# Key and value weights of layer 1 requested during layer 0's output projection, in a two-layer encoder kernel on eight cores

## The chip, the cores and the metric

The kernel runs as one program on the 8 cores of one Trainium2 chip. Each core has its own TensorE (PE), VectorE (DVE), ScalarE (ACT), GpSimd (POOL) and SyncE (SP) and 16 DMA engines. The metric is the device time in microseconds (us) of the slowest core, as the median of several runs. Each core computes 32 of the 256 tokens of the output; there is no exchange between cores, so all of them read all weights.

## What is computed

Two layers over 256 tokens of width 2048, all in float32. The parts that matter here:

```
h = x
h = h + diff_attention(rms_norm(h, a_norm), a_w_qkv, ..., a_w_o, rel_bias, 0)       # layer 0
h = h + peer(rms_norm(h, ffn_norm[0]), peer_w_query[0], sub_keys[0], u[0], v[0])
k_sh, v_sh = shared_kv(h, kv_norm, kv_w, kv_k_norm)
h = h + sliding_window_attention(rms_norm(h, b_norm), k_sh, v_sh, b_w_q, ..., b_w_o) # layer 1
h = h + peer(rms_norm(h, ffn_norm[1]), peer_w_query[1], sub_keys[1], u[1], v[1])

def peer(xt):                            # per token
    q = (xt @ w_query).reshape(8 heads, 2 halves, 128)
    experts, gates = the 16 best of 128 x 128 product keys, per head
    a = gelu(sum_d u[experts] * xt)
    return sum over 128 experts of (g * a) * v[experts]
```

`kv_w` is 2048 x 512 in float32, 4 MB.

## The kernel before

**Stages.** A core projects and attends for the 128 tokens of its window in layer 0: query, key and value weights (`qkv`, 48 MB), the output projection (`o0`, 16 MB) and the query projection of the experts (`pq0`, 16 MB). Then come layer 0's expert rows: 128 slots per token, each with a row of `u0` and one of `v0`, gathered for 128 tokens at once, so 256 gathers of 1 MB. Then layer 1: `kv` (4 MB) for the 128 tokens, and for the core's own 32 tokens `bq`, `o1` and `pq1` (16 MB each), and at last 32 slots with 64 gathers.

**Units and places.** Everything from the memory of the chip comes in units of 1 MB, 128 partitions x 2048 floats. `RING_ORDER` lists them in the order of use. In the weight stages of layer 0 they go round the 8 places of `raw` (`RING`). From the first expert row on there are 15 places (`WIDE`): the 8 of `raw`, 3 of `wide_w` (where the split weights `whi` and `wlo` lay) and 4 of `wide_h` (where `hT`, the turned tokens of layer 0, lay). A unit may be requested when the unit that had its place before has been used (`PREVIOUS`, `freed`, `wait_free`).

**Queues.** SP requests the weights in order (line 1284): it waits for the place, issues the DMA, goes to the next. POOL requests the expert rows in order (`experts_pool`, line 1181), with `u` of slot k ahead of `v` of slot k - 4, and a few small tensors: `g_row` (line 1338) and `g_last` (line 1341) ahead of layer 0's rows, and `subk` (line 1344) behind them. A DMA that has been issued sits in its queue until the DMA engines come to it.

**Who uses what.** A `u` unit is multiplied and summed by DVE (line 1197), a `v` unit by 8 recorded matmuls on PE (line 1249). `kv` is 4 units with 8 recorded matmuls each (line 477), after h is complete (line 1255) and has been turned (lines 963, 967). `bq`, `o1`, `pq1` are used a unit at a time by `own_unit_pe` (line 953). The first expert row of layer 1 can be asked for once the scores of the first half of `pq1` are in and DVE has chosen (`idx`, line 1151).

**Layer 0's output projection.** Its 16 units are used in the order of `pieces_order`: 8 plain units first, whose rows stand in the program's `oT`, then 8 that are split in a high and a low part by ACT (line 420) and DVE (line 427). The relative-bias rows (`bias_sb`) are read a last time by 8 matmuls of `own_biases` (line 737), at piece 12 of 32. The turned tokens of rows 0 to 1023 (the first two units of `hT`) are last read by the last `qkv` piece, since those of `o0` and `pq0` have their own plain copies.

Of the kernel before, what the change touches and what calls it, by code (L numbers as in the profile page):

```python
# [26 lines left out]
P = 128  # L27
# [3 lines left out]
NB = 512  # L31
QUARTERS = D // NB
# [3 lines left out]
KVH = 4  # L36
# [18 lines left out]
RING, WIDE = 8, 15  # L55
UNIT = 2048
PIECE = UNIT // 2
SPLITS = 3
# [66 lines left out]

RING_ORDER, PIECE0, GROUP0, GROUPS, RING_AT = [], {}, {}, dict(WEIGHTS), {}
OWN0 = {name: n * OWN_UNITS for n, name in enumerate(OWN_WEIGHTS)}
_piece = _group = 0


def _ring(name, i):
    RING_AT[name, i] = len(RING_ORDER)
    RING_ORDER.append((name, i))


def _ring_experts(layer):
# [4 lines left out]
for _name, _n in WEIGHTS:  # L141
    PIECE0[_name], GROUP0[_name] = _piece, _group
    for _i in range(_n * PIECES // 2):
        _ring(_name, _i)
    _piece += _n * PIECES
    _group += _n
    if _name == "pq0":
        _ring_experts(0)
# [14 lines left out]
def by_queue(name):  # L163

    return name in PIECE0 or name in OWN0


FIRST_WIDE = RING_AT["u0", 0]
PLACE, PREVIOUS, LANDING, _seen, _last = [], [], [], {}, {}
for _unit, (_name, _) in enumerate(RING_ORDER):  # L170
    _place = _unit % RING
    if _unit >= FIRST_WIDE:
        _place = (_unit - FIRST_WIDE) % WIDE
        if _place < RING:
            _place = (FIRST_WIDE + _place) % RING
    _at = _place, by_queue(_name)
    _seen[_at] = _seen.get(_at, 0) + 1
    PLACE.append(_place)
    LANDING.append(_seen[_at])
    PREVIOUS.append(_last.get(_place))  # L180
    _last[_place] = _unit
# [36 lines left out]
def build(nc, d):  # L218
    ctx = ExitStack()
    with ctx:  # L220
        def sb(name, shape, dt=F32, c=ctx):
            return c.enter_context(nc.sbuf_tensor(name, shape, dt))

        def sem(name):
            return ctx.enter_context(nc.semaphore(name))
# [79 lines left out]
        with ExitStack() as c:  # L305
            peer0 = selection_buffers("_0", PICKED[0], SLOTS[0], c)
            xT = sb("xT", [P, 2 * 4, P], c=c)
            g_last = sb("g_last", [P, NB], c=c)
        with ExitStack() as c:
            h_own = sb("h_own", [P, NB], c=c)  # L310
            xs = sb("xs", [P, NB], c=c)
            own_sum = sb("own_sum", [P, 1], c=c)
            kvT = sb("kvT", [P, KC, P], c=c)
            bqT = sb("bqT", [P, KC, OWN], c=c)
            o1T = sb("o1T", [P, KC, OWN], c=c)
            pq1T = sb("pq1T", [P, 4, COPIES, OWN], c=c)
            with ExitStack() as c2:
                k1 = sb("k1", [P, KVH * HD], c=c2)
                k1d = sb("k1d", [P, KVH, 2, HD], c=c2)
                v1 = sb("v1", [P, KVH * HD], c=c2)  # L320
                piece1 = sb("piece1", [P, NB], c=c2)
                squares1 = sb("squares1", [P, NB], c=c2)
                qT1 = sb("qT1", [P, KVH, 4, OWN], c=c2)
                kT1 = sb("kT1", [P, KVH, P], c=c2)
                s1 = sb("s1", [P, 2, KVH, P], c=c2)
                pT1 = sb("pT1", [P, 2, KVH, P], c=c2)
            with ExitStack() as c2:
                peer1 = selection_buffers("_1", PICKED[1], SLOTS[1], c2)
# [3 lines left out]

        landed = {True: [sem(f"weights_landed{k}") for k in range(WIDE)], False: [sem(f"rows_landed{k}") for k in range(WIDE)]}
        x_in = [sem(f"x_in{c}") for c in range(QUARTERS)]
        start_in, consts, subk_in, rel_in = map(sem, ("start_in", "consts", "subk_in", "rel_in"))
        far_in, g_in, kv_turned, kv_op = map(sem, ("far_in", "g_in", "kv_turned", "kv_op"))
# [3 lines left out]
        hi_done, lo_done, consumed, evac = map(sem, ("hi_done", "lo_done", "consumed", "evac"))  # L342

        sq_ready, ms_ready, root_ready, xg_ready, turned, ht_hi, ht_lo = map(
            sem, ("sq_ready", "ms_ready", "root_ready", "xg_ready", "turned", "ht_hi", "ht_lo"))
# [8 lines left out]
        own_bias, bias1_ready = sem("own_bias"), sem("bias1_ready")  # L354
        scored1, s1_min, p1_ready, p1_normed, p1_turned, pt1_ready, pv1_done, o1_op = map(
            sem, ("scored1", "s1_min", "p1_ready", "p1_normed", "p1_turned", "pt1_ready", "pv1_done", "o1_op"))
        h_ready, own_picked, own_ready, inverse_ready, inverse_picked = map(
            sem, ("h_ready", "own_picked", "own_ready", "inverse_ready", "inverse_picked"))
# [15 lines left out]
        def freed(unit):  # L374

            name, i = RING_ORDER[unit]
            if name in PIECE0:
                n = 2 * i + 1
                if (name, n) in SPLIT_NO:
                    return lo_done, SPLIT_NO[name, n] + 1  # L380
                return consumed, PIECE0[name] + n + 1
            if name in OWN0:
                return own_used, OWN0[name] + i + 1
            return (u_done if name[0] == "u" else v_done), SLOT0[int(name[1])] + i + 1
# [650 lines left out]
        def pq1_take_dve(v, half):  # L1035
            v.wait_ge(own_used, OWN0["pq1"] + (half + 1) * HALF_UNITS)
            nc.vector.tensor_scalar(peer1["pqr"][:, half, 0:HALF], ps[:, PQ1_BANKS[half], 0:HALF], rstd[:, N_PQ1:N_PQ1 + 1], None,
# [137 lines left out]
        def experts_pool(g, layer):  # L1175
            for kind, k in experts_order(SLOTS[layer]):
                unit = RING_AT[kind + str(layer), k]
                if kind == "u" and k % TOPK == 0:
                    g.wait_ge(idx_ready, PICKED[0] * layer + k // TOPK + 1)
                wait_free(g, unit)  # L1180
                g.indirect_dma_start(place(unit), None, d[kind + str(layer)],  # L1181
                                     bass.IndirectOffsetOnAxis(ap=peers[layer]["idx"][:, k:k + 1], axis=0)).then_inc(landing(unit), 16)
# [82 lines left out]
        S_WINDOW, S_FAR, S_O0, S_PQ0 = range(4)  # L1265
# [25 lines left out]
        def _(g):  # L1291
# [14 lines left out]
            n = MAPS // KVH  # L1306
# [29 lines left out]
            g.wait_ge(xg_ready, QUARTERS * (S_O0 + 1))  # L1336
            g.dma_start(copies[:, :], d["copies"]).then_inc(copies_in, 16)
            g.dma_start(g_row[:, :], d["g_ffn0"].to_broadcast([P, D])).then_inc(g_in, 16)
            g.wait_ge(xg_ready, QUARTERS * (S_PQ0 + 1))
            for q in range(QUARTERS):  # L1340
                g.dma_start(g_last[quadrant(q), :], quarter(d["g_ffn1"], q).to_broadcast([OWN, NB])).then_inc(g_last_in, 16)
            experts_pool(g, 0)
            g.wait_ge(psc_done, 4)
            g.dma_start(subk[:, :, :], d["subk"][1]).then_inc(subk_in, 16)
            experts_pool(g, 1)
# [93 lines left out]
        def _(v):  # L1439
# [120 lines left out]
            def query_own():  # L1560
# [3 lines left out]
                piece_scale(v, link, K1)  # L1564
                v.wait_ge(own_used, OWN0["bq"] + OWN_UNITS)
                scaled(piece1[:, :], ps[:, BQ_BANK, :], N_OWN).then_inc(q1_taken, 1)
# [283 lines left out]
```

## Time and profile before

| | us |
|---|---|
| median of 3 runs | 1564.78 (1564.14 to 1571.75) |
| the profiled execution, time | 1567.93 |
| its span, slowest core (core 5) | 1566.0 |
| spans of the eight cores | 1551.2 to 1566.0 |
| DMA: moved by core 5, mean rate | 485.20 MB, 310 GB/s |
| PE, DVE, POOL, ACT busy | 1085.4, 727.1, 471.3, 335.9 |

The span runs from the first to the last instruction of core 5. The 1.9 us between it and the time lie outside all that the trace shows. Stages on core 5, by their first instructions: `qkv` to 294, `o0` to 354, `pq0` to 414, expert rows of layer 0 to 1230, `kv` to 1250, the rest of layer 1's weights to 1346, its expert rows to the end.

### The profile page before, as it was taken

What the parts mean: (1) busy time and instruction counts of PE and PEld (TensorE: products, weight loads), DVE (VectorE), ACT (ScalarE), POOL (GpSimd) and SP (SyncE); (2) the same over time, 40 slices, a digit from 0 to 9 for tenths busy, and PEclk for the clock granted to TensorE, in tenths of its full rate; (3) what the DMA queues carried; (4) which work ended last, traced back from release to release, by engine and by line L of the source; (5) the groups of instructions that cost most, each with busy time, mean ns of one, the idle gap of its engine ahead of it and who ended that gap; (6) DMA issues with size and microseconds to landing.
All of it is one profiled execution on the core that took longest, in us unless ns stands there. A gap on an engine that the chain in (4) does not pass through costs nothing.

```text
span 1566.0 us, 10148 instructions; the slowest of 8 cores (1551.2 to 1566.0 us)
## 1 busy us (share of the span) xinstructions
PE 1085.4 (69%) x3558; PEld 535.4 (34%) x3558; DVE 727.1 (46%) x1188; ACT 335.9 (21%) x657; POOL 471.3 (30%) x383
## 2 busy tenths in 40 slices
PE   4989999999687666766766776666656876522333
PEld 3777788665332222222222222222212421200000
DVE  4667686366864454454443333343321220363332
ACT  3647667354210101101010000000000120110000
POOL 2131120000584344344344434344410000272320
PEclk9999999999898999899998899999987986555555
DMA  9985675488999999999999999999999799999998
GB/s 272 288 278 198 207 230 180 163 293 305 313 338 344 331 342 335 343 343 334 345 332 343 337 338 344 333 344 335 344 334 341 255 333 345 316 339 340 340 340 280
DMA packets 68881, 485.20 MB, mean 310 GB/s; under 512 B 8304, under 2 KB 8496, under 8 KB 10592
## 3 DMA queue, kind: packets, MB, share of 16 engines
q0 software_dynamic: 48768, 343.72, 65.3%
q1 hardware_dynamic: 20064, 140.85, 26.6%
q8 instruction: 28, 0.46, 0.1%
q14 instruction: 21, 0.17, 0.0%
HBM read 483.49 MB, written 1.05 MB: 309 GB/s over the span
## 4 chain that ended last, share of the span: by engine, by line
DMA 56%; PE 29%; POOL 5%; DVE 3%; issue 2%; ACT 2%; another core or an unknown queue 2%; SPq 0%; POOLq 0%; DVEq 0%; ACTq 0%
DMA raw<-in_v,idx 20%; DMA wide_h<-in_v,idx 14%; DMA wide_w<-in_v,idx 13%; PE ps L1249 7%; PE ps L489 5%; PE ps L491 5%; PE ps L490 5%; PE ps L477 3%; DMA wide_w<-in_u,idx 3%; POOL raw L1181 2%; DMA raw<-in_qkv 2%; DMA raw<-in_pq 2%; DMA raw<-in_o 2%; POOL wide_h L1181 1%
## 5 line engine op out<-in xcount | busy, mean ns | idle before, releaser
L1249 PE MATMUL ps<-raw,diag 128*128 128x512 f32 (+1 forms) x664 | 313.9, 751 | 210.7 <-DMA raw<-in_v,idx 168.7
L1197 DVE CUSTOM_DVE_ANT_0 raw<-raw,xg 128x2048 f32<-128x2048 f32 x86 | 197.1, 2291 | 290.1 <-DMA raw<-in_u,idx 290.1
L1249 PEld LDWEIGHTS ps<-raw,diag 128*128 128x128 f32 (+1 forms) x664 | 114.2, 201 | 409.5 <-issue 341.6
L1249 PE MATMUL ps<-wide_h,diag 128*128 128x512 f32 (+1 forms) x352 | 166.9, 745 | 116.1 <-DMA wide_h<-in_v,idx 92.6
L1181 POOL DMA_INDIRECT raw<-in_u,idx x86 | 140.0, 1628 | 232.2 <-PE ps L1249 193.4
L427 DVE TENSOR_TENSOR wlo<-raw,whi 128x1024 fp32r<-128x1024 f32 x128 | 165.0, 1292 | 90.3 <-ACT whi L420 89.7
L1249 PE MATMUL ps<-wide_w,diag 128*128 128x512 f32 (+1 forms) x264 | 125.6, 788 | 78.1 <-DMA wide_w<-in_v,idx 70.0
L489 PE MATMUL ps<-whi,hT 128*128 128x512 f32 x384 | 163.6, 426 | 20.0 <-DVE wlo L427 17.9
L420 ACT ACTIVATE whi<-raw 128x1024 fp32r<-128x1024 f32 x128 | 133.8, 1057 | 95.3 <-PE ps L491 87.0
L1197 DVE CUSTOM_DVE_ANT_0 wide_h<-wide_h,xg 128x2048 f32<-128x2048 f32 x41 | 94.0, 2292 | 129.6 <-DMA wide_h<-in_u,idx 129.6
L491 PE MATMUL ps<-whi,hT 128*128 128x512 f32 x384 | 152.5, 397 | 0.0
L490 PE MATMUL ps<-wlo,hT 128*128 128x512 f32 x384 | 152.0, 396 | 0.0
L1230 ACT ACTIVATE ga<-ua,rstd 128x4 f32<-128x4 f32 x40 | 12.0, 299 | 633.4 <-DVE ua L1197 633.4
L1181 POOL DMA_INDIRECT wide_w<-in_u,idx x33 | 47.5, 1439 | 296.3 <-DVE idx L1151 209.4
L1249 PEld LDWEIGHTS ps<-wide_h,diag 128*128 128x128 f32 (+1 forms) x352 | 61.0, 201 | 220.5 <-issue 174.8
L1197 DVE CUSTOM_DVE_ANT_0 wide_w<-wide_w,xg 128x2048 f32<-128x2048 f32 x33 | 75.6, 2292 | 118.6 <-DMA wide_w<-in_u,idx 118.6
L1249 PEld LDWEIGHTS ps<-wide_w,diag 128*128 128x128 f32 (+1 forms) x264 | 44.8, 204 | 158.5 <-issue 135.9
L1181 POOL DMA_INDIRECT wide_h<-in_u,idx x41 | 67.6, 1648 | 101.5 <-PE ps L1249 99.6
L1181 POOL DMA_INDIRECT raw<-in_v,idx x83 | 84.6, 1019 | 44.5 <-issue 19.4
L489 PEld LDWEIGHTS ps<-whi,hT 128*128 128x128 f32 x384 | 73.6, 192 | 46.8 <-DVE wlo L427 18.2
L1224 ACT ACTIVATE diag<-ident,w 128x128 f32<-128x128 f32 x128 | 41.3, 391 | 181.2 <-DVE w L1190 163.3
L490 PEld LDWEIGHTS ps<-wlo,hT 128*128 128x128 f32 x384 | 73.9, 192 | 16.6 <-issue 3.4
(247 smaller groups left out, 952.9 us busy)
## 6 DMA issues: line engine op xcount, KB each, us to landing
raw<-in_qkv SPq DMA_DIRECT2D x48, 1024.0 KB, 12.1
raw<-in_o SPq DMA_DIRECT2D x25, 1024.0 KB, 5.2
raw<-in_pq SPq DMA_DIRECT2D x25, 1024.0 KB, 10.9
raw<-in_bq SPq DMA_DIRECT2D x9, 1024.0 KB, 7.2
bias_sb<-bias_rows POOLq DMA_DIRECT2D x32, 128.0 KB, 9.0
raw<-in_kv SPq DMA_DIRECT2D x4, 1024.0 KB, 16.8
wide_h<-in_bq SPq DMA_DIRECT2D x4, 1024.0 KB, 15.6
wide_h<-in_o SPq DMA_DIRECT2D x4, 1024.0 KB, 25.6
```

What stands on the lines that cost most here:

```text
L420: nc.scalar.activation(whi[:, s % SPLITS, :], piece_raw(name, n), ACT.Copy).then_inc(hi_done, 1)
L427: nc.vector.tensor_tensor(wlo[:, s % SPLITS, :], piece_raw(name, n), whi[:, s % SPLITS, :].bitcast(F32), ALU.subtract).then_inc(lo_done, 1)
L477: last = nc.tensor.matmul(ps[:, bank, :], plain_of(k), rows[:, y * NB:(y + 1) * NB], start=(k == 0), stop=(k == KC - 1))
L489: nc.tensor.matmul(out, x_hi, w_hi, start=(k == 0), stop=False)
L490: nc.tensor.matmul(out, x_hi, w_lo, start=False, stop=False)
L491: last = nc.tensor.matmul(out, x_lo, w_hi, start=False, stop=(k == KC - 1))
L1181: g.indirect_dma_start(place(unit), None, d[kind + str(layer)], bass.IndirectOffsetOnAxis(ap=peers[layer]["idx"][:, k:k + 1], axis=0)).the ...
L1197: nc.vector.tensor_tensor_reduce(out=rows, in0=rows, in1=xg[:, :], scale=1.0, scalar=0.0, op0=ALU.mult, op1=ALU.add, accum_out=b["ua"][:, ...
L1224: nc.scalar.activation(b["diag"][:, x, 0:width], spread, ACT.Copy, scale=b["w"][:, j * G + x:j * G + x + 1]).then_inc(diag_ready, 1)
L1230: nc.scalar.activation(b["ga"][:, slots], b["ua"][:, slots], ACT.Gelu_apprx_tanh, scale=rstd[:, norm:norm + 1]).then_inc(gelu_done, 1)
L1249: last = nc.tensor.matmul(to, peers[layer]["diag"][:, k % G, 0:width], place(unit)[:, q * NB:(q + 1) * NB], start=(k == 0), stop=(k == n - 1))
```

## The change

The four `kv` units get places of their own and stand in `RING_ORDER` behind units 9, 11 and 15 of `o0` and unit 1 of `pq0`. Units 2 and 3 go to the first two places of `wide_h`, free when `qkv` is done. Units 0 and 1 go to a new tensor `spare` in the memory of the bias rows, free when the last of these has been read. `g_last`, which lay in the way, moves to memory of layer 1, and its four DMAs from ahead of the expert rows to behind them. The expert rows of layer 0 then go round 13 places, and from `bq` on there are 15 again, the two of `wide_h` last.

```diff
+PARKED = {("o0", 9): ("kv", 2), ("o0", 11): ("kv", 3), ("o0", 15): ("kv", 0), ("pq0", 1): ("kv", 1)}
+PARKED_AT = {("kv", 2): RING + SPLITS, ("kv", 3): RING + SPLITS + 1, ("kv", 0): WIDE, ("kv", 1): WIDE + 1}
+PLACES = WIDE + 2
...
     RING_ORDER.append((name, i))
+    if (name, i) in PARKED:
+        _ring(*PARKED[name, i])
...
-FIRST_WIDE = RING_AT["u0", 0]
...
-    _place = _unit % RING
-    if _unit >= FIRST_WIDE:
-        _place = (_unit - FIRST_WIDE) % WIDE
...
+FIRST_ROWS, FIRST_OWN = RING_AT["u0", 0], RING_AT["bq", 0]
...
+    if _unit in (FIRST_ROWS, FIRST_OWN):
+        _kept = [_p for _p in PARKED_AT.values() if _unit == FIRST_ROWS or _p >= WIDE]
+        _order = [(_turn + _p) % RING for _p in range(RING)] if _unit == FIRST_ROWS else _order[_turn:] + _order[:_turn]
+        _order += [_p for _p in range(RING, WIDE) if _p not in _kept and _p not in _order]
+        _turn = 0
...
-            g_last = sb("g_last", [P, NB], c=c)
+            spare = sb("spare", [P, PLACES - WIDE, UNIT], c=c)
...
+            elif PLACE[unit] >= WIDE:
+                eng.wait_ge(own_bias, KVH)
+            elif RING_ORDER[unit] in PARKED_AT:
+                eng.wait_ge(consumed, PIECE0["o0"])
             elif PLACE[unit] >= RING:
                 eng.wait_ge(consumed, PIECE0["kv"])
...
             g.dma_start(g_row[:, :], d["g_ffn0"].to_broadcast([P, D])).then_inc(g_in, 16)
-            g.wait_ge(xg_ready, QUARTERS * (S_PQ0 + 1))
+            experts_pool(g, 0)
+            g.wait_ge(h_ready, QUARTERS)
             for q in range(QUARTERS):
                 g.dma_start(g_last[quadrant(q), :], quarter(d["g_ffn1"], q).to_broadcast([OWN, NB])).then_inc(g_last_in, 16)
-            experts_pool(g, 0)
             g.wait_ge(psc_done, 4)
```

No instruction of PE, DVE or ACT changes its place or its shape; only the memory that some of them read is another. SP's queue from the output projection of layer 0 on, before (a row is a request, with what it waits for; `x8` is eight of them; `lo_done` and `consumed` say that a place's former unit has been used):

```order
L1284 DMA raw<-in_o0 128x2048 [waits lo_done] x8
L1284 DMA raw<-in_o0 128x2048 [waits consumed] x8
L1284 DMA raw<-in_pq0 128x2048 [waits lo_done] x8
L1284 DMA raw<-in_pq0 128x2048 [waits consumed] x2
L1284 DMA raw<-in_pq0 128x2048 [waits lo_done] x2
```

and after:

```order
L1307 DMA raw<-in_o0 128x2048 [waits lo_done] x8
L1307 DMA raw<-in_o0 128x2048 [waits consumed] x2
L1307 DMA wide_h<-in_kv 128x2048 [waits consumed]
L1307 DMA raw<-in_o0 128x2048 [waits consumed] x2
L1307 DMA wide_h<-in_kv 128x2048 [waits consumed]
L1307 DMA raw<-in_o0 128x2048 [waits consumed] x4
L1307 DMA spare<-in_kv 128x2048 [waits own_bias]
L1307 DMA raw<-in_pq0 128x2048 [waits lo_done] x2
L1307 DMA spare<-in_kv 128x2048 [waits own_bias]
L1307 DMA raw<-in_pq0 128x2048 [waits lo_done] x6
```

Four requests have come in between those of `o0` and `pq0`. SP's queue around the end of layer 0's expert rows, before (`u_done` and `v_done`: an expert row has been used; `consumed`: a `kv` unit has; `own_used`: a unit of `bq`, `o1` or `pq1` has):

```order
L1284 DMA raw<-in_kv 128x2048 [waits u_done]
L1284 DMA raw<-in_bq 128x2048 [waits v_done]
L1284 DMA raw<-in_bq 128x2048 [waits u_done]
...
L1284 DMA wide_w<-in_bq 128x2048 [waits u_done]
L1284 DMA wide_h<-in_bq 128x2048 [waits v_done] x4
L1284 DMA raw<-in_bq 128x2048 [waits v_done]
L1284 DMA raw<-in_bq 128x2048 [waits consumed] x4
L1284 DMA raw<-in_bq 128x2048 [waits own_used]
```

and after:

```order
L1307 DMA wide_w<-in_bq 128x2048 [waits v_done]
L1307 DMA wide_w<-in_bq 128x2048 [waits u_done]
...
L1307 DMA raw<-in_bq 128x2048 [waits v_done] x4
L1307 DMA wide_w<-in_bq 128x2048 [waits v_done]
L1307 DMA wide_h<-in_bq 128x2048 [waits consumed] x2
L1307 DMA wide_w<-in_bq 128x2048 [waits own_used]
```

Before, four `kv` and eleven `bq` units take the places of the last 15 expert rows, and four `bq` units wait for `kv` units to be used. Now thirteen `bq` units take the places of the last 13 expert rows, two wait for `kv` units 2 and 3, and the last for the first `bq` unit, as before.

## Rows read from the trace of the kernel before

**Rows 1.** The page's 40 slices of the span: share and rate of the DMA engines.

```profile
DMA  9985675488999999999999999999999799999998
GB/s 272 288 278 198 207 230 180 163 293 305 313 338 344 331 342 335 343 343 334 345 332 343 337 338 344 333 344 335 344 334 341 255 333 345 316 339 340 340 340 280
```

**Rows 2.** The chain of waits from 1140 us on: start, length, what ran or landed.

```profile
1224.70 5.38 PE ps L1249 x8
...
1236.16 12.10 PE ps L477 x28
...
1248.38 1.82 PE ps L477 x4
...
1281.45 28.81 DMA raw<-in_o
...
1311.07 33.46 DMA raw<-in_pq
...
1356.17 0.18 DVE idx L1151
```

**Rows 3.** Stretches: engines' busy us (instructions), PE clock, DMA share, GB/s.

```profile
303.00:328.00 25.00, 25.00 (x86) 12.45 (x85) 9.09 (x22) 9.74 (x22) 0.00 (x0) 1.00 0.72 251
328.00:370.00 42.00, 38.85 (x160) 27.38 (x159) 30.18 (x45) 26.79 (x47) 3.05 (x6) 1.00 0.98 321
370.00:400.00 30.00, 29.02 (x110) 18.05 (x109) 22.09 (x66) 11.90 (x15) 5.31 (x4) 1.00 0.86 286
400.00:420.00 20.00, 13.89 (x56) 8.44 (x54) 17.05 (x41) 7.53 (x10) 8.99 (x7) 1.00 0.97 302
```

**Rows 4.** Timeline of SP's requests: first start, time over all, what, count.

```profile
302.73 8.72 SPq L1284 DMA_DIRECT2D raw<-in_o  x3
327.73 10.76 SPq L1284 DMA_DIRECT2D raw<-in_pq  x4
```

**Rows 5.** Line 737 (last reads of the bias rows) and timeline of DVE at 361 us.

```profile
L737 PE MATMUL ps<-bias_sb,pick x8: 379/391/403, 319.0 to 319.3; 128*32 128x256 f32 x8
...
361.53 1.29 DVE L520 TENSOR_TENSOR xg<-h,g_row 128x512 f32<-128x512 f32 x2
```

**Rows 6.** Timeline of POOL's requests; DMA issues of the page (KB, us to landing).

```profile
340.51 0.53 POOL L1338 DMA_DIRECT2D g_row<-in_g_ffn  x1
...
389.35 1.01 POOL L1181 DMA_INDIRECT raw<-in_u,idx  x1 [19.48 <-PE ps L477]
...
g_row<-in_g_ffn POOLq DMA_DIRECT2D x1, 1024.0 KB, 12.8
```

**Rows 7.** Line 1181 from 500 to 1100 us: ns min/median/max, then time to landing.

```profile
L1181 POOL DMA_INDIRECT raw<-in_u,idx x52: 932/1896/2617, 498.3 to 1075.1; - x52
...
DMA to landing us min/median/max: 38.8/42.6/44.5
```

**Rows 8.** Later stretches, columns as in rows 3.

```profile
500.00:1100.00 600.00, 407.43 (x776) 158.57 (x776) 257.76 (x373) 51.79 (x135) 256.95 (x194) 0.91 0.99 339
1149.00:1225.00 76.00, 40.83 (x66) 16.24 (x66) 10.77 (x12) 3.28 (x10) 0.00 (x0) 0.78 0.99 338
1225.00:1235.00 10.00, 9.22 (x47) 5.89 (x46) 4.62 (x9) 2.51 (x7) 0.00 (x0) 0.83 0.86 292
1235.00:1241.00 6.00, 6.00 (x24) 3.36 (x22) 1.75 (x7) 1.88 (x4) 0.00 (x0) 1.00 0.03 8
1241.00:1252.00 11.00, 11.00 (x43) 4.51 (x45) 0.94 (x3) 0.74 (x2) 0.00 (x0) 1.00 0.82 284
1252.00:1345.00 93.00, 68.05 (x480) 20.71 (x473) 14.31 (x51) 13.81 (x45) 0.00 (x0) 0.71 0.99 338
```

**Rows 9.** Timeline of SP's requests around the end of layer 0's rows.

```profile
1149.07 9.92 SPq L1284 DMA_DIRECT2D raw<-in_kv  x4
...
1230.10 22.35 SPq L1284 DMA_DIRECT2D raw<-in_bq  x6
...
1239.71 12.73 SPq L1284 DMA_DIRECT2D raw<-in_bq  x5
```

More of the change, by code:

```diff
@@ L143 @@
     for _i in range(_n * PIECES // 2):
-        _ring(_name, _i)
+        if (_name, _i) not in PARKED_AT:
+            _ring(_name, _i)
     _piece += _n * PIECES
@@ L165, in by_queue @@
     return name in PIECE0 or name in OWN0
-FIRST_WIDE = RING_AT["u0", 0]
-PLACE, PREVIOUS, LANDING, _seen, _last = [], [], [], {}, {}
-for _unit, (_name, _) in enumerate(RING_ORDER):
-    _place = _unit % RING
-    if _unit >= FIRST_WIDE:
-        _place = (_unit - FIRST_WIDE) % WIDE
-        if _place < RING:
-            _place = (FIRST_WIDE + _place) % RING
-    _at = _place, by_queue(_name)
+FIRST_ROWS, FIRST_OWN = RING_AT["u0", 0], RING_AT["bq", 0]
+PLACE, PREVIOUS, LANDING, _seen, _last, _turn = [], [], [], {}, {}, 0
+for _unit, _what in enumerate(RING_ORDER):
+    if _unit in (FIRST_ROWS, FIRST_OWN):
[3 more added lines that the diff above has]
+        _turn = 0
+    elif _unit < FIRST_ROWS:
+        _order = list(range(RING))
+    if _what in PARKED_AT:
+        _place = PARKED_AT[_what]
+    else:
+        _place = _order[_turn]
+        _turn = (_turn + 1) % len(_order)
+    _at = _place, by_queue(_what[0])
     _seen[_at] = _seen.get(_at, 0) + 1
@@ L316, in build @@
             pq1T = sb("pq1T", [P, 4, COPIES, OWN], c=c)
+            g_last = sb("g_last", [P, NB], c=c)
             with ExitStack() as c2:
@@ L331, in build @@
         ps = ctx.enter_context(nc.psum_tensor("ps", [P, 8, NB], F32))
-        landed = {True: [sem(f"weights_landed{k}") for k in range(WIDE)], False: [sem(f"rows_landed{k}") for k in range(WIDE)]}
+        landed = {True: [sem(f"weights_landed{k}") for k in range(PLACES)], False: [sem(f"rows_landed{k}") for k in range(PLACES)]}
         x_in = [sem(f"x_in{c}") for c in range(QUARTERS)]
@@ L393, in place @@
                 return raw[:, n, :]
+            if n >= WIDE:
+                return spare[:, n - WIDE, :]
             return wide_w[:, n - RING, :] if n < RING + SPLITS else wide_h[:, n - RING - SPLITS, :]
```

## The prediction

> **What bounds the kernel now.** I read the 40 slices of the page first [rows 1]. From about 400 us on the DMA engines are busy in nearly every slice, at 330 to 345 GB/s. Two places stand out: the stretch from 120 to 310 us, where they are at 163 to 230 GB/s, and the one slice of 255 GB/s around 1235 us. Then the chain of waits [rows 2]: behind 1281 us it runs over landings of `in_o` (28.8 us) and `in_pq` (33.5 us). So from 400 us to the end the time is the number of bytes still to be moved, at the rate of a full queue, plus the time in which the queue has nothing. Last I cut the span into stretches. Between 500 and 1100 us the engines are 0.99 busy at 339 GB/s [rows 8]; a unit of 1.0486 MB takes 1.0486 / 0.339 = **3.09 us**. The stretch from 1252 to 1345 us reads the same, 0.99 and 338. Between them lies the pause: share 0.86 at 1225 to 1235, 0.03 at 1235 to 1241, 0.82 at 1241 to 1252. That is 1.4 + 5.8 + 2.0 = 9.2 us of idle engines.
>
> **What is moved: four units, 12.4 us of transfer.** They leave the stretch behind 400 us, where each costs 3.09 us, and go to 303 to 332 us. Whether they are free there is a sum of idle DMA time [rows 3]. Units 2 and 3 are requested behind the `o0` requests that start at 302.7 and about 311 us [rows 4]; the last `qkv` piece is long used by then, so neither waits. From 303 to 328 us the engines are idle for 0.28 x 25 = 7.0 us, and the two need 6.2: free. Unit 0 follows `o0` 15 at about 328 us. It waits for the last bias rows, read at 319.0 us [rows 5], so it does not hold SP either. Unit 1 goes at about 332, behind the second `pq0` request. These two find 0.8 us idle until 370, then 0.14 x 30 = 4.2 and 0.03 x 20 = 0.6: 5.6 us, and 0.8 was left of the first stretch. The four small `g_last` transfers (0.26 MB, 0.8 us at that rate) leave this stretch for the pause. 6.2 us against some 7: nothing is left over, at worst 1 us.
>
> Who might feel the crowding? `pq0` units land at most 6 us later. `pq0` is requested from 327.7 us on, eight units ahead of use [rows 4], and its first unit is used at 354, so PE keeps its lead. The tightest is `g_row`: it took 12.8 us to land after its issue at 340.5 [rows 6], so until 353.3, and DVE first needs it at 361.5 [rows 5]. Six us later is still in time, with 2 us to spare. I take nothing for it, and up to 2 us for the range.
>
> By the Trainium skill (page "HBM Reference", section "Specifications (TRN2)") two cores share a memory stack and each has about 358 GB/s when both stream, some 425 when one streams alone. By that a parked unit that falls into its neighbour's idle time costs 2.5 us (an estimate, 1.05 MB at 425) in place of 3.09, and four take 9.9 us out of the idle time, not 12.4. The trace leans to it: 251 GB/s at a share of 0.72 is 349 while busy, above the 339 of the full stream. It would only make the fit roomier; the sum is not changed by it.
>
> **Thirteen places in place of fifteen, in the rows.** A gather takes 42.6 us from issue to landing, never under 38.8 [rows 7]. At 3.09 us a unit that is 13.8 of the 15 places waiting in the queue, so only one or two are landed and in use. With 13 places some 11.8 wait. The longest issue on POOL in that stretch takes 2.6 us. The queue has a cover of 36 us against it, where it had 42. The cost is nothing between 500 and 1100 us. In the run-up from 414 us POOL issues at 1.2 to 3 us each, while the first rows are used from 415 us on; the 14th row finds the place of the first free. Nothing there either.
>
> **What the two places cost at the end of the rows.** Here the gain is halved. SP's requests begin when POOL's are all out, at 1149 us [rows 9], and share the engines with the rows still queued. In the 76 us until the last row lands (1224.6) they move 338 GB/s x 76 = 25.7 MB = 24.5 units [rows 8]: 13 rows and 11.5 units of SP. When the last row is there, SP has asked for as many units as there are places but one: 14 before, 12 now, and what of them is still under way is the same. So the rows end when 2 units less have been moved: **2 x 3.09 = 6.2 us earlier**. The `kv` weights no longer stand in the way, but the number of requests ahead was the limit, and it fell by the two places.
>
> Then the pause. PE ends the rows at 1230.1 and needs 6.1 us to `kv`, then 12.10 + 0.12 + 1.82 = 14.0 us for its four units, 3.5 each [rows 2]. Before, the place of each is refilled: SP's next requests come from 1239.7 on, at 3.5 us each for the four `kv` places, and the fifth, for the first `bq` place, at 1252.1 [rows 9]. Now `kv` 0 and 1 lie where nothing is refilled, and the next requests come with the use of `kv` 2 and 3, so at the third and fourth of these moments. Two transfers less run in the pause: **idle time grows by 6.2 us**, from 9.2 to about 15. From the request at 1252.1 on both kernels have asked for the same units, all of `bq`, and the rest has the same lengths: the row of `o1` and `pq1` landings, the 12 us from the 11th `pq1` unit to `idx` at 1356.2, and layer 1's rows at full rate.
>
> Sum: 12.4 us leave the full stretch, 6.2 come back as pause. `subk` and `g_last` now load inside the pause; `g_last` is read only behind `o1`, after 1310 [rows 2]. 1566.0 - 6.2 = 1559.8 us of span, 1561.7 of time for this execution, and against the median of the runs 1564.8 - 6.2 = **1558.6 us**. Its own range, from 1 us of leftover, 2 for `g_row`, and one unit more or less under way when the rows end (3.1 us), is 1555 to 1562.
>
> **Rivals.**
>
> *The whole 12.4 us.* It needs a pause as long as before, so two more requests in flight through it, or the stretch behind it having slack to catch up. The rows speak against both: the two `bq` requests wait for `kv` units by the order, and 1252 to 1345 us runs at 0.99 [rows 8]. It would give 1552.4.
>
> *No gain.* The four transfers don't find idle time but push `pq0` and the first rows on. From 328 to 370 us the engines are 0.98 busy [rows 3], so if the idle time of 370 to 400 is bound to PE's and DVE's pace of freeing places rather than open to a backlog, two units (6.2 us) are carried into the full stretch. They would cancel the 6.2 above: 1564.8. Against it: a backlog is just what fills gaps between requests.
>
> *Slower.* Thirteen places are too few: the place of a `v` row waits for PE, which shares its groups of four with DVE and ACT, and POOL then issues late. It decides from the point where under one row is left queued, since one issue can take 2.6 us. Then a loss of 0.02 in the share over the 750 us of rows costs 15 us and gives 1564.8 - 6.2 + 15 = 1573.6. With 11.8 rows queued that is far off.
> The Trainium skill (page "SBUF — State Buffer", section "SBUF: two separate sides") has the rule that would drive it: descriptors of GpSimd's DMAs can't be written while DVE is in a two-port mode, and the engines starve. The trace has it in mild form, as issues of `u` rows between 0.93 and 2.6 us [rows 7]; the queue ahead covers them.
>
> **How the numbers follow.** Forecast 0.66, whole gain 0.12, no gain 0.15, slower 0.07. The range must leave out no more than 2 in 10. I take 1552.0 to 1566.0: forecast, whole gain, and no gain with a margin for the measurement. A measurement of this kernel tells about 0.5% (7.8 us) from no change, so faster means under 1557.0. Of the forecast's own range 1555 to 1562 about a third lies below that (0.22); with the whole gain 0.34. Slower by over 0.5% (above 1572.6) takes the slower rival alone, 0.06. The rest is 0.60.
>
> **What would show it.** In the trace of the changed kernel: `kv` landings before 345 us; DMA share near 1.0 from 303 to 328 and above 0.95 from 370 to 400; the first row of `u0` asked for at the same time, 389 us [rows 6]; time to landing of gathers 36 us in place of 42.6 and still 339 GB/s; the last matmul of line 1249 in layer 0 at about 1224 in place of 1230; a pause with some 15 us of idle engines, not 9; from the first `bq` unit on the same lengths as before. The forecast is wrong if the first row is asked for later, if the share between 500 and 1100 us falls below 0.98, or if the rows end by 12 us earlier or not at all.

## The result, and the profile after

| | before | after |
|---|---|---|
| median, us (20 runs each) | 1567.78 | 1560.1 |
| ratio, 95% interval | | 0.9943 (0.9924 to 0.9962) |
| span of the profiled execution, slowest core | 1566.0 | 1559.8 |
| span of core 5 | 1566.0 | 1556.0 |

The change is worth 8.9 us (6.0 to 11.9) by the ratio; 6.2 had been forecast. The median of 1560.1 stands against a forecast of 1558.6, and the median of the kernel before reads 3.0 us higher over 20 runs than over the three that the forecast started from. Three of the 20 runs after took 1604 to 1611 us, a slow state that every kernel here shows now and then, and the ratio compares the other runs. The rows below are those of core 5, the core of the rows ahead, which is not the slowest after. Where a mean of the eight cores is given, it is that of the profiled execution.

SP's requests in the timeline (first start, length over all, what, count), to be read against [rows 4] and [rows 9]:

```profile
301.97 0.43 SPq L1307 DMA_DIRECT2D wide_h<-in_kv  x1
...
310.36 0.43 SPq L1307 DMA_DIRECT2D wide_h<-in_kv  x1
...
326.59 0.44 SPq L1307 DMA_DIRECT2D spare<-in_kv  x1
...
330.77 0.43 SPq L1307 DMA_DIRECT2D spare<-in_kv  x1
...
1221.99 0.33 SPq L1307 DMA_DIRECT2D wide_w<-in_bq  x1
1238.47 3.98 SPq L1307 DMA_DIRECT2D wide_h<-in_bq  x2
1244.01 0.33 SPq L1307 DMA_DIRECT2D wide_w<-in_bq  x1
```

The four `kv` requests come 0.6 to 1.4 us ahead of where they were expected, and none held SP. The last of them landed at 348.8, where all had been expected before 345. At the end of the rows SP asks for the thirteenth `bq` unit at 1222.0, when the last `v` row has been used, and then for nothing until `kv` 2 is used, 16.5 us later. Before it had asked again 9.6 us after 1230.1.

Stretches of core 5 after, columns as in rows 3 (length, busy us of PE, PEld, DVE, ACT, POOL, PE clock, DMA share, GB/s):

```profile
303.00:328.00 25.00, 25.00 (x88) 12.83 (x87) 8.17 (x19) 8.60 (x21) 0.00 (x0) 1.00 0.97 315
330.00:389.00 59.00, 55.87 (x221) 36.97 (x220) 43.46 (x92) 33.49 (x57) 1.85 (x3) 1.00 1.00 342
389.00:450.00 61.00, 45.40 (x137) 24.36 (x136) 49.80 (x102) 16.98 (x27) 40.34 (x26) 0.89 0.98 322
500.00:1100.00 600.00, 415.72 (x773) 162.42 (x774) 256.95 (x374) 51.57 (x135) 253.00 (x194) 0.89 0.99 338
1217.00:1227.00 10.00, 9.22 (x48) 5.99 (x47) 4.73 (x9) 2.61 (x7) 0.18 (x1) 0.83 0.96 337
1227.00:1239.00 12.00, 12.00 (x37) 5.92 (x36) 1.64 (x7) 1.77 (x4) 2.47 (x5) 1.00 0.15 47
1217.00:1244.00 27.00, 26.22 (x110) 13.76 (x112) 7.31 (x18) 5.22 (x12) 2.65 (x5) 0.94 0.54 186
1244.00:1337.00 93.00, 67.17 (x488) 21.13 (x480) 14.31 (x51) 13.65 (x45) 0.00 (x0) 0.74 1.00 337
```

The same cuts of the kernel before:

```profile
330.00:389.00 59.00, 55.85 (x224) 37.37 (x223) 43.19 (x84) 33.21 (x56) 3.05 (x6) 1.00 0.96 324
389.00:450.00 61.00, 45.38 (x138) 24.34 (x137) 51.09 (x111) 18.13 (x29) 40.25 (x26) 0.89 0.96 307
1225.00:1252.00 27.00, 26.22 (x110) 13.76 (x112) 7.32 (x18) 5.13 (x12) 0.00 (x0) 0.94 0.66 226
```

Read them as a ledger of idle engines. From 303 to 328 us the share goes from 0.72 [rows 3] to 0.97: 6.2 us more of transfers. From 330 to 389 it goes from 0.96 to 1.00, 2.4 us; from 389 to 450 from 0.96 to 0.98, 1.2 us. The pause, the 27 us from the landing of the last row to the request for the last `bq` unit, goes from 0.66 to 0.54: 9.2 us idle before, 12.4 after. In the middle of the rows nothing changed, 0.99 and 338 against 339 GB/s [rows 8], and PE's work from `kv` on has the same lengths. The chain of waits of core 5 after:

```profile
1216.59 5.38 PE ps L1272 x8
1222.00 0.70 DVE h L1278
...
1228.05 12.10 PE ps L500 x28
...
1240.27 1.83 PE ps L500 x4
...
1273.21 28.65 DMA wide_w<-in_o
...
1302.65 33.36 DMA wide_w<-in_pq
...
1346.76 0.19 DVE idx L1174
```

Against [rows 2] the rows end 8.1 us earlier (1222.0 for 1230.1), and `o1` and `pq1` are waited for as long as before (28.7 and 33.4 us). In the mean of the eight cores the first row is asked for 1.6 us earlier, the rows take 7.0 us less (833.2 for 840.2, from the first request to the last matmul), and what is behind them takes 1.9 us less. Each core's rows are shorter, by 2.7 to 14.4 us. Time to landing of a gather, at line 1204 from 500 to 1100 us:

```profile
DMA to landing us min/median/max: 33.3/36.3/38.5
```

36.3 us for 42.6 [rows 7], which is two units of 3.1 us less in the queue, at the same rate.

### The profile page after: what moved, and what is told of

The parts are those of the page before. It is cut to its first block, busy times and chain, and to the rows that moved or that the text cites. A ratio compares the mean times of both kernels' runs of the same rounds, so it can differ in the third digit from the quotient of the medians.

```text
span 1559.8 us, 10148 instructions; the slowest of 8 cores (1541.2 to 1559.8 us)
## 1 busy us (share of the span) xinstructions
PE 1088.3 (70%) x3558; PEld 537.6 (34%) x3558; DVE 727.9 (47%) x1188; ACT 335.7 (22%) x657; POOL 472.4 (30%) x383
## 4 chain that ended last, share of the span: by engine, by line
DMA 55%; PE 31%; POOL 4%; DVE 4%; issue 3%; ACT 2%; another core or an unknown queue 1%; SPq 0%; POOLq 0%; DVEq 0%; ACTq 0%
DMA raw<-in_v,idx 29%; DMA raw<-in_u,idx 7%; DMA wide_w<-in_v,idx 7%; PE ps L1272 7%; DMA wide_h<-in_v,idx 6%; PE ps L512 5%; PE ps L514 5%; PE ps L513 5%; PE ps L500 3%; DMA wide_w<-in_pq 2%; POOL raw L1204 2%; DMA wide_w<-in_o 2%; DVE wlo L450 1%; DMA raw<-in_qkv 1%; PE ps L976 1%
## 5 line engine op out<-in xcount | busy, mean ns | idle before, releaser
L1272 PE MATMUL ps<-raw,diag 128*128 128x512 f32 (+1 forms) x776 | 375.6, 746 | 248.2 <-DMA raw<-in_v,idx 190.5
L1220 DVE CUSTOM_DVE_ANT_0 raw<-raw,xg 128x2048 f32<-128x2048 f32 x98 | 224.5, 2291 | 322.0 <-DMA raw<-in_u,idx 322.0
L1272 PEld LDWEIGHTS ps<-raw,diag 128*128 128x128 f32 (+1 forms) x776 | 137.7, 205 | 483.8 <-issue 404.5
L1204 POOL DMA_INDIRECT raw<-in_u,idx x98 | 155.6, 1588 | 301.9 <-PE ps L1272 234.5
L1272 PE MATMUL ps<-wide_w,diag 128*128 128x512 f32 (+1 forms) x280 | 134.6, 744 | 80.1 <-DMA wide_w<-in_v,idx 75.9
L1253 ACT ACTIVATE ga<-ua,rstd 128x4 f32<-128x4 f32 x40 | 11.9, 298 | 629.2 <-DVE ua L1220 629.2
L1272 PE MATMUL ps<-wide_h,diag 128*128 128x512 f32 (+1 forms) x224 | 98.3, 801 | 68.1 <-DMA wide_h<-in_v,idx 58.3
L1204 POOL DMA_INDIRECT raw<-in_v,idx x97 | 101.7, 1049 | 63.0 <-DVE ua L1220 25.0
L1220 DVE CUSTOM_DVE_ANT_0 wide_h<-wide_h,xg 128x2048 f32<-128x2048 f32 x27 | 61.9, 2292 | 95.1 <-DMA wide_h<-in_u,idx 95.1
L1204 POOL DMA_INDIRECT wide_h<-in_u,idx x27 | 42.9, 1589 | 180.5 <-DVE idx L1174 118.7
L512 PEld LDWEIGHTS ps<-whi,hT 128*128 128x128 f32 x384 | 73.9, 193 | 47.9 <-DVE wlo L450 20.3
L514 PEld LDWEIGHTS ps<-whi,hT 128*128 128x128 f32 x384 | 73.9, 193 | 16.8
## 6 DMA issues: line engine op xcount, KB each, us to landing
wide_h<-in_bq SPq DMA_DIRECT2D x4, 1024.0 KB, 10.4
```

The source lines that it names most:

```text
L512: nc.tensor.matmul(out, x_hi, w_hi, start=(k == 0), stop=False)
L514: last = nc.tensor.matmul(out, x_lo, w_hi, start=False, stop=(k == KC - 1))
L1220: nc.vector.tensor_tensor_reduce(out=rows, in0=rows, in1=xg[:, :], scale=1.0, scalar=0.0, op0=ALU.mult, op1=ALU.add, accum_out=b["ua"][:, ...
L1253: nc.scalar.activation(b["ga"][:, slots], b["ua"][:, slots], ACT.Gelu_apprx_tanh, scale=rstd[:, norm:norm + 1]).then_inc(gelu_done, 1)
L1272: last = nc.tensor.matmul(to, peers[layer]["diag"][:, k % G, 0:width], place(unit)[:, q * NB:(q + 1) * NB], start=(k == 0), stop=(k == n - 1))
```

## Experiments

The forecast could be right for a reason that was wrong. It said that the moved weights bring 12.4 us and that the two places lost take half of them back. The change does both at once. So the parts were made one at a time, and then each step was undone.

**The parts.** Three kernels ran beside the changed one. `c1_after` is the changed kernel.

> The changed kernel once more, as the mark for the three beside it. Theory (bytes and pause): two units less are moved before the rows of layer 0 end and the pause behind them grows by two units, so 6.2 us under the kernel before, ratio 0.996; the 20 runs so far gave 0.9943 (8.9 us). If the theory of bytes and pause is all there is, the stretch from the first request of a u0 row to the landing of the last v0 row is 6 us shorter than before on every core. Rival (a better rate of the rows with fewer queued): that stretch is shorter by more than 6 us at the same bytes, with over 339 GB/s between 500 and 1100 us.

Measured: 0.9964 (0.9937 to 0.9992), 5.7 us of 1586. On this chip every kernel took some 18 us longer, with 334 to 337 GB/s in the rows, so these kernels are to be compared with each other and with their own runs of before.

`c2_rows13_only`: nothing parked, but 13 places for the rows.

```diff
-PARKED = {("o0", 9): ("kv", 2), ("o0", 11): ("kv", 3), ("o0", 15): ("kv", 0), ("pq0", 1): ("kv", 1)}
-PARKED_AT = {("kv", 2): RING + SPLITS, ("kv", 3): RING + SPLITS + 1, ("kv", 0): WIDE, ("kv", 1): WIDE + 1}
+PARKED = {}
+PARKED_AT = {}
...
-FIRST_ROWS, FIRST_OWN = RING_AT["u0", 0], RING_AT["bq", 0]
+FIRST_ROWS, FIRST_OWN = RING_AT["u0", 0], RING_AT["kv", 0]
...
-        _kept = [_p for _p in PARKED_AT.values() if _unit == FIRST_ROWS or _p >= WIDE]
+        _kept = [RING + SPLITS, RING + SPLITS + 1] if _unit == FIRST_ROWS else []
```

> The kv units back at their old place in the order, behind the rows; the rows of layer 0 keep 13 places, and from kv on there are 15 again. Theory (bytes and pause): the rows end 6.2 us earlier, since SP has 12 units requested and not 14; right behind them two units go into the two places of wide_h, which fill the pause no better than before, so the pause grows by 6.2 us of idle and the time is that of the kernel before, ratio 1.000 (0.998 to 1.002). Rival (thirteen places cost rate): slower than before, and the changed kernel would hide such a loss. Rival (fewer queued help by themselves): ratio 0.995 as in the changed kernel, and the moved weights would be worth nothing.

`c3_park_two`: two units parked, 15 places for the rows.

```diff
-PARKED = {("o0", 9): ("kv", 2), ("o0", 11): ("kv", 3), ("o0", 15): ("kv", 0), ("pq0", 1): ("kv", 1)}
-PARKED_AT = {("kv", 2): RING + SPLITS, ("kv", 3): RING + SPLITS + 1, ("kv", 0): WIDE, ("kv", 1): WIDE + 1}
+PARKED = {("o0", 15): ("kv", 0), ("pq0", 1): ("kv", 1)}
+PARKED_AT = {("kv", 0): WIDE, ("kv", 1): WIDE + 1}
```

> Only kv 0 and 1 are requested early, into spare; kv 2 and 3 stay behind the rows, and the rows of layer 0 keep 15 places. Theory (bytes and pause): before the rows end SP has 14 units requested as before, so they end at the same time; in the pause only the places of kv 2 and 3 are refilled, so it has 6.2 us more of idle engines; two units (6.2 us) less are left behind it. Net nothing: ratio 1.000 (0.998 to 1.002). Rival (a moved unit is worth its 3.1 us of transfer): 6.2 us faster, ratio 0.996. Rival (half of each moved unit, 1.5 us): 0.998.

Measured: `c2` 0.9976 (0.9942 to 1.0011), `c3` 0.9991 (0.9964 to 1.0017). `c3` is what was expected: two units moved into idle time, and no gain that can be told from nothing, though its interval also admits the 0.998 of half a unit's gain. It is the direct comparison for the two places: beside `c1` on the same chip its rows take 6.2 us longer in the mean of the cores (848.1 for 841.9), two units at 3.1 us. Its pause has more idle time, though less than the 6.2 us that had been counted: the slowest core has the last 27 us at 0.56, for 0.66 on core 5 before, and the mean of the cores is 11.9 us idle for 8.2 before, on another chip:

```profile
1241.00:1268.00 27.00, 26.22 (x106) 13.73 (x110) 7.32 (x18) 4.96 (x12) 2.65 (x5) 0.94 0.56 186
```

`c2` by itself settled nothing; it can't be told from `c1` either. But its pause is nearly full on its slowest core, where 6.2 us more of idle time had been expected:

```profile
1230.00:1257.00 27.00, 26.22 (x110) 13.76 (x112) 7.32 (x18) 5.28 (x12) 2.65 (x5) 0.94 0.88 294
```

So the expectation had been worked out wrongly. With `kv` in the ring and 13 places, SP has two units less requested when the rows end, but asks for two more at once, into the free places of `wide_h`, and for four more as `kv` is used. Two transfers go from beside the rows into the pause. That is a gain, not a loss. It ran again, with both readings stated:

> Once more the kernel in which the rows of layer 0 have 13 places and the kv units stay behind them (15 places from kv on), since its first ratio, 0.9976 (0.9942 to 1.0011), told nothing apart. Two readings by now. A (the prediction's: the moved transfers gain 12.4 us, the two places cost 6.2): without the move nothing is left but the cost; ratio 1.000 or above. B (own weights requested ahead of the end of the rows share the engines with them and delay them; the two units less that can be requested run in the pause instead, which has room): the rows end 6.2 us earlier, the pause is shorter in idle time by 6.2 us, ratio 0.996, the same as the changed kernel, and the move of the kv weights has no part in its gain.

Measured: 0.9979 (0.9963 to 0.9995), 3.3 us faster (0.8 to 5.8). Its slowest core, in the cuts 60 us before the first row request, the run-up of 61 us, the rows, the pause:

```profile
329.00:389.00 60.00, 56.85 (x229) 38.41 (x228) 42.66 (x82) 33.44 (x56) 1.06 (x2) 1.00 0.94 316
389.00:450.00 61.00, 45.39 (x137) 25.23 (x136) 50.85 (x112) 18.62 (x29) 39.17 (x24) 0.86 0.91 305
500.00:1100.00 600.00, 410.76 (x774) 159.68 (x775) 257.25 (x374) 51.58 (x135) 252.30 (x194) 0.90 0.99 339
1220.00:1247.00 27.00, 25.30 (x112) 13.47 (x114) 7.31 (x18) 5.16 (x12) 2.66 (x5) 1.00 1.00 335
```

The pause is full, 1.00 for 0.66. Against that, the stretches ahead are emptier, here with the run-up at 0.91. In the mean of the cores the pause has 8.0 us less of idle time than before, and the time up to 61 us behind the first row request has 2.5 us more, 0.8 of it since `g_last` has left. Reading A, a ratio of 1.000 or more, is out. Reading B holds in direction, and its 0.996 is too much: the interval ends above it. Nor does it follow that parking has no part in the gain of the changed kernel. With 13 places the runs don't tell: 0.9964 against 0.9976 on one chip, with wide overlap, and 0.9943 against 0.9979 in different sets of runs, with intervals that just miss each other.

**If fewer places for the rows are a gain, still fewer are more.** The place list is cut to nine for the rows, and the others come back from `kv` (`d2`, nothing parked) or `bq` on (`d3`, four parked), those that hold `kv` last:

```diff
-        _order += [_p for _p in range(RING, WIDE) if _p not in _kept and _p not in _order]
+        _left = [_p for _p in range(WIDE) if _p not in _kept and _p not in _order]
+        _order += sorted(_left, key=lambda _p: _p in PARKED_AT.values())
+        if _unit == FIRST_ROWS:
+            _order = _order[:9]
```

> The kv units behind the rows as before; the rows of layer 0 have only 9 places; from kv on there are 15, so six more units are requested right when the last row has been used. A (places for rows are worth 3.1 us each): slower than 13 places by 12 us, ratio 1.004 to 1.008. B: six units less share the engines with the rows, which end 18 to 20 us earlier; the 9 us of idle time in the pause are filled, the rest of the six units can't fit and comes late (kv itself must land before PE can use it): 7 to 10 us faster than before, ratio 0.994 to 0.996. Rival C (nine are too few to keep the queue full): the share between 500 and 1100 us falls under 0.98 and the ratio rises over 1.

> The changed kernel with 9 places for the rows of layer 0 in place of 13, all the others from bq on (the two that hold kv units last). A: four places less cost 12 us: ratio about 1.004. B: with kv parked the pause has room for six to seven units, and four more of the bq units run in it in place of beside the rows: the rows end 19 us earlier than before and the idle time of the pause is nearly gone: 18 to 20 us faster than before, ratio 0.987 to 0.989. C: the queue runs empty in the rows: slower, with a share under 0.98 between 500 and 1100 us.

Measured: `d2_rows9_only` 0.9969 (0.9955 to 0.9984), `d3_rows9` 0.9907 (0.9890 to 0.9924). Reading A had wanted 1.004 or more for both and is out here too. Both miss the ranges of reading B on the slow side: `d2` is 4.9 us under before where 7 to 10 were expected, and `d3` 14.6 us where 18 to 20 were. Nine places don't starve the queue: 0.99 and 339 GB/s from 500 to 1100 us in `d3`, and the pause is full:

```profile
500.00:1100.00 600.00, 414.78 (x776) 161.37 (x776) 259.08 (x374) 51.58 (x135) 256.55 (x194) 0.90 0.99 339
1205.00:1232.00 27.00, 25.03 (x110) 13.47 (x114) 7.32 (x18) 5.28 (x12) 2.65 (x5) 1.00 1.00 337
```

The `o1` and `pq1` waits of `d3` are about as long as before:

```profile
1215.96 12.10 PE ps L503 x28
...
1261.57 31.65 DMA raw<-in_o
...
1294.04 33.07 DMA wide_h<-in_pq
```

`d2` shows where the parked weights are worth something: beside `d3` on the same chip it is 9.7 us slower, and it can't be told from `d1` with its 13 places. Its rows end 10.5 us sooner after their first request than in `d1` (821.8 for 832.3), but what is behind them takes 11.4 us more. Without the parked weights the pause has to carry `kv` and `bq` both, more than fits, and a new wait stands in the chain behind `kv`:

```profile
1237.72 21.03 DMA wide_w<-in_bq
...
1276.86 31.90 DMA raw<-in_o
```

**More places in the pause.** The memory of `g_row` is unused behind layer 0's query projection, and that of `xg` from the last `u` row until `pq1`. `c4_two_more` gives both to `bq` units (`xg` once only):

```diff
+        if _unit == FIRST_OWN:
+            _order += [OVER_G, OVER_XG]
...
+            elif PLACE[unit] == OVER_G:
+                eng.wait_ge(xg_ready, QUARTERS * (S_PQ0 + 1))
+            elif PLACE[unit] == OVER_XG:
+                eng.wait_ge(u_done, SLOT0[0] + SLOTS[0])
```

> The changed kernel, and from bq on two places more: the memory of g_row (unused behind layer 0's query projection) and, once, that of xg (free after the last u0 row). SP asks for bq 13 and 14 right when the last v0 row has been used, and for bq 15 and the first o1 unit when kv 2 and 3 have. Theory (bytes and pause): the rows end as in the changed kernel, the pause has two transfers more in it and 6.2 us less idle, and the time is 6.2 us under the changed kernel, ratio to before 0.990 to 0.992. Rival (the pause is PE's, and what follows is bound by PE or by latencies): the same time as the changed kernel.

Measured: 0.9912 (0.9880 to 0.9944), against 0.9964 of `c1` on the same chip. SP's requests have come in where they were missing, and the pause of the slowest core goes from 0.45 (`c1`, first fence) to 0.83 (`c4`, second):

```profile
1235.00:1262.00 27.00, 26.22 (x110) 13.70 (x113) 7.34 (x19) 5.28 (x12) 2.66 (x5) 0.95 0.45 164
```

```profile
1249.00:1276.00 27.00, 24.84 (x110) 13.47 (x114) 7.32 (x18) 5.13 (x12) 2.65 (x5) 1.00 0.83 277
```

SP's timeline of `c4` in the same stretch:

```profile
1254.45 0.52 SPq L1321 DMA_DIRECT2D g_row<-in_bq  x1
1255.02 0.67 SPq L1321 DMA_DIRECT2D xg<-in_bq  x1
1270.56 0.33 SPq L1321 DMA_DIRECT2D wide_h<-in_bq  x1
```

The two slowest cores of `c4` had a granted clock of 0.834 in this execution, the others 0.851 to 0.862, so the mean of the cores is the better measure: 13.2 us of idle time in the 27 us of `c1`, 6.7 in those of `c4`. That is the two transfers that had been forecast. So the idle time of the pause counts, and is not covered by PE's own chain. The counter-test puts the two places on top of a pause that is already full:

> 9 places for the rows of layer 0 and the two extra places (g_row, xg) from bq on. B: after the cut to 9 the pause is all but full, so the two extra requests find little room: 0 to 2 us under the one with 9 places alone, ratio 0.986 to 0.988, where on top of 13 places they were worth 6 us. If the extra places are worth 6 us here too, the pause is not what limits, and B is wrong.

Measured: 0.9903 (0.9885 to 0.9921), against 0.9907 of `d3`. The two places are worth some 8 us over a pause half empty (0.9912 for 0.9964, with intervals that just overlap), and nothing that can be seen over a full one.

**Undoing the steps of the change.** `e1_park_late` requests the same four units behind `pq0` 12 to 15:

```diff
-PARKED = {("o0", 9): ("kv", 2), ("o0", 11): ("kv", 3), ("o0", 15): ("kv", 0), ("pq0", 1): ("kv", 1)}
+PARKED = {("pq0", 12): ("kv", 2), ("pq0", 13): ("kv", 3), ("pq0", 14): ("kv", 0), ("pq0", 15): ("kv", 1)}
```

> The changed kernel with the four kv requests behind pq0 units 12 to 15 (from about 372 us on) and not behind o0 9 to pq0 1. The places are the same. Theory (a moved transfer is free only in idle time of the DMA engines): the engines have some 2 us idle left until 389 us and 4 in the run-up of the rows to 450 us, against 12.4 us of transfer; 6 us are left over and push the rows, so the 6 us of the changed kernel are nearly gone: ratio 0.999 to 1.001. Rival (it is enough that the kv weights are out of the way before the rows end): the ratio of the changed kernel, 0.994 to 0.996.

Measured: 1.0001 (0.9985 to 1.0016). The whole gain is gone with the same requests 54 to 75 us later (377 to 385 us on its slowest core, 302 to 331 on core 5 of the changed kernel): the run-up is full (0.99), the rest is pushed into the rows, which take 5 to 6 us longer than in `d1`, `e2` and the changed kernel, with 13 places as well (838.3 us for 831.9 to 833.2 in the mean of the cores), and the pause is as empty as in the changed kernel:

```profile
392.00:453.00 61.00, 44.76 (x135) 23.60 (x133) 49.71 (x108) 18.83 (x29) 38.99 (x27) 0.89 0.99 345
...
1229.00:1256.00 27.00, 26.22 (x113) 13.70 (x115) 7.54 (x19) 5.29 (x12) 2.66 (x5) 0.94 0.45 160
```

`e2_no_refill` leaves the two `wide_h` places that held `kv` empty from `bq` on (the line that adds them back is for the rows only):

> The changed kernel, but the two places of wide_h that held kv 2 and 3 are not used again: 13 places from bq on too. Theory (the pause is idle time that counts): bq 13 and 14 are requested only when bq 0 and 1 have been used, 22 us behind the end of the rows in place of 16 and 20; two transfers less run in the pause, 5 to 6 us more of idle engines, ratio 0.999 to 1.000. Rival (the pause is covered by PE's own chain, its idle time costs nothing): the ratio of the changed kernel.

Measured: 0.9988 (0.9975 to 1.0001), against 0.9943 of the changed kernel, which did not run beside `e1` and `e2`; the interval of `c1`, on the other chip, overlaps with this one. The pause of its slowest core is at 0.29, and the mean of the cores has 15.7 us idle for 12.0 in the changed kernel. The rows are as short as there (831.9 for 833.2), and what is behind them takes 337.3 us for 331.9:

```profile
1219.00:1246.00 27.00, 26.22 (x109) 13.64 (x111) 7.31 (x18) 5.04 (x12) 2.66 (x5) 0.92 0.29 113
```

**Versions that beat the changed kernel.** `d3` again, and 11 places with the two extra ones:

> Nine places for the rows of layer 0 and parked kv once more, as the mark for the next: ratio 0.989 to 0.992, rows' queue never empty (0.99 busy from 500 to 1100 us), no idle time in the pause.

> Parked kv, 11 places for the rows, and g_row and xg as places from bq on. Theory (own weights belong in the pause, as many as fit): two units more than with nine places are requested ahead of the end of the rows, and two fewer of the 22 us of pause are unfilled, so the pause is full as with nine; the run-up of the rows at 389 to 450 us has 1 to 2 us less idle time than with nine places. Ratio 0.988 to 0.991, at most 2 us under the kernel with nine places. If it is slower than that one by 6 us, the number of rows' places matters by itself and not by what SP can request.

Measured: `e3_rows9` 0.9904 (0.9879 to 0.9928), `e4_two_more_rows11` 0.9890 (0.9870 to 0.9910), 1550.9 us against 1568.5 of before. That is about 8 us under the changed kernel. Between these two nothing is told apart. The pause of `e3` was not quite full on its slowest core, 0.88 where no idle time had been expected; the mean of its cores is 0.5 us.

In the table, rows is the time from the first request of a row to the last matmul of layer 0's rows, and behind is the time from there to the end, both as the mean of the eight cores. `c1` to `c4` are of the slower chip.

| kernel | parked | places for rows | places from `bq` on | ratio | rows, us | behind, us |
|---|---|---|---|---|---|---|
| before | 0 | 15 | 15 | 1 | 840.2 | 333.8 |
| changed (`c1`) | 4 | 13 | 15 | 0.9943 (0.9964) | 833.2 (841.9) | 331.9 (336.9) |
| `e1` | 4, late | 13 | 15 | 1.0001 | 838.3 | 333.1 |
| `e2` | 4 | 13 | 13 | 0.9988 | 831.9 | 337.3 |
| `c3` | 2 | 15 | 15 | 0.9991 | 848.1 | 334.8 |
| `c2`, `d1` | 0 | 13 | 15 | 0.9976, 0.9979 | 842.4, 832.3 | 336.8, 333.7 |
| `d2` | 0 | 9 | 15 | 0.9969 | 821.8 | 345.1 |
| `d3`, `e3` | 4 | 9 | 15 | 0.9907, 0.9904 | 821.1, 821.7 | 334.2, 333.8 |
| `c4` | 4 | 13 | 17 | 0.9912 | 842.9 | 331.6 |
| `d4` | 4 | 9 | 17 | 0.9903 | 820.1 | 334.0 |
| `e4` | 4 | 11 | 17 | 0.9890 | 826.0 | 328.0 |

The length of the rows goes with their places, some 3 us for each, whether weights are parked or not, unless the parked ones come so late that they push the rows (`e1`). What is behind them tells whether the pause could take the units that were held back.

## Why the prediction was right, and where it wasn't

**What bounds the kernel.** Right. Nothing that was tried changed the rate in the rows; on one chip at a time it is 338 to 340 or 334 to 337 GB/s on all cores. In the eight kernels `d1` to `e4`, which ran on one chip, the engines are busy for 1435 to 1439 us in the mean of the cores, while their idle time goes from 102 to 120 us and makes nearly all of the difference.

**Four units into idle time.** It is right that a moved transfer is free only in idle time: `e1` moves only the time of the request and loses the whole gain. The size of the gap was right in the first stretch, 7.0 us idle with 6.2 used on core 5. `g_row` was the tightest point; up to 2 us had been allowed for it, and it landed at 351.9, 1.4 us earlier than before, so DVE's first use of it had no wait:

```profile
359.26 1.23 DVE L450 TENSOR_TENSOR wlo<-raw,whi 128x1024 fp32r<-128x1024 f32 x1 [0.24 <-ACT whi L443]
360.40 1.29 DVE L543 TENSOR_TENSOR xg<-h,g_row 128x512 f32<-128x512 f32 x2
```

The Trainium skill's figure for a core that streams beside an idle neighbour (page "HBM Reference", section "Specifications (TRN2)") had made the fit roomier; at a share of 0.97 the stretch now moves 315 GB/s, 325 while busy, which is below the 339 of the full queue and not above, so this trace doesn't show the higher rate.

**Thirteen places in the rows.** Right: 36.3 us to landing, no rate lost. With nine places the queue still holds the rate; fewer were not run.

**The end of the rows.** The direction of both was right, rows that end 6.2 us earlier and a longer pause. Core 5 shows 8.1 us (1.1 of them because its first row was asked for 1.1 us earlier), the mean of the cores rows that are 7.0 us shorter. The growth of the pause was put too high: 3.2 us on core 5 and 3.8 in the mean, in place of 6.2. About 1.2 us of the difference is that `g_last` and `subk` (0.39 MB together) now load in the pause; the prediction says so, and takes nothing for it in its sum. The rest stays open.

**What the two places do was named the wrong way round.** The step counts rightly that SP has two units less requested when the last row is there, so that the rows end two units earlier. Yet it reads "What the two places cost at the end of the rows. Here the gain is halved", and its sum takes the two places for a loss of 6.2 us out of 12.4. They are where the earlier end comes from: each place less for the rows is one own unit less that shares the engines with them. With 15 places for the rows and two units parked no gain is seen (`c3`, 0.9991); with 13 and nothing parked there are 3.3 us (`d1`); with nine places and four parked the gain grows to 14.6 (`d3`), and with nine and nothing parked it stays at 4.9 (`d2`). What the parked weights do, by these runs, is leave room in the pause for `bq` units that else stand beside the rows. Four units parked with 15 places for the rows is the case that would test it head on; it was not run. The sum came out since for 13 places both ways of counting give two units. Someone who had believed the reason would have looked for more places for the rows, and missed the gain that lies with fewer (0.9907 for 0.9943).

**The size.** 8.9 us (6.0 to 11.9) in the long comparison, 5.7 (1.3 to 10.0) in the second. The 6.2 lie in both intervals. The ledger of core 5 has 6.2 + 2.4 + 1.2 - 3.2 = 6.6 us less idle time, for 12.4 - 6.2. In the mean of the eight cores the idle time from 300 us to the first row request falls from 10.6 to 1.5 us, that of the 61 us behind it from 3.4 to 2.4, and that of the pause grows from 8.2 to 12.0: 6.3 us net. So both terms of the sum were too large, 10.1 us filled for 12.4 and 3.8 given back for 6.2, and the errors cancel; that the net agrees so well is in part luck. The profiled spans are 10.4 us shorter in the mean, and the ledger doesn't hold the rest: the first 300 us, which the change doesn't touch, have 3.3 us more of idle time, and the engines are busy for 6.4 us less over the same bytes. With one profiled execution of each kernel, whether that is more than scatter stays open.

**The rivals.** The whole 12.4 us: no; it would have needed two more requests in flight through the pause, as the rival says, and `c4` shows what they bring. No gain: no, but `e1` shows how near it is, some 50 to 75 us of request time. Slower by too few places: no, at 13 or at nine. The rule of starved descriptors (the Trainium skill, page "SBUF — State Buffer", section "SBUF: two separate sides") shows no loss here even with a queue of 24 us in place of 42; that the longer issues of `u` rows come from it is not shown by any run. The rate stayed at 338 GB/s in `e3`, where gathers landed after this time:

```profile
DMA to landing us min/median/max: 20.1/24.1/25.8
```

## What to carry to other kernels

Where a kernel is bound by bytes, keep a ledger of idle DMA time, stage by stage, and ask of every transfer whether it runs beside other transfers or in time that was idle; only the second is free. A deep prefetch queue is no good in itself: requests for the next stage that are let in early share the engines with what the current stage still waits for, so give the current stage just as many buffers as keep its queue from running empty, and hold the rest back for the pause behind it, as far as that has room (`d2` had too little, and gained nothing over `d1` that can be seen). When a change bundles a gain with a supposed cost, run each half alone before believing the sum.

## What the runs showed of the hardware

Nine places of 1 MB for the gathers were enough for 0.99 of the DMA engines and 338 to 340 GB/s, with 24 us from request to landing; fifteen gave the same rate with 42.6. While SP's direct transfers and POOL's gathers were both queued, from 1149 to 1225 us on core 5 before, the gathers took 53.0% of the engines' time and SP's transfers 46.3%, and the last rows of layer 0 landed some 6 us apart in place of 3.1 (13 rows in the 76 us of [rows 8]). A request of SP did not queue behind the gathers: the first `kv` unit was asked for at 1149.1 and landed after 10.7 us, while `subk`, a small transfer of POOL issued at 1146.6, landed only at 1226.1, behind all the rows. That is how a few early requests of SP delay the stage that is still waiting for its rows by their full size.
